# The positive part, the root and the square of an MLP shared out anew between ScalarE and VectorE

**Profiler page.** The page is one execution under the profiler, slowest core; times in us unless marked ns, Lnnn a source line. Parts: engine busy times, 40 slices in busy tenths (PEclk is TensorE's granted clock), DMA queues, the critical chain, the costliest instruction groups (busy, mean ns, idle before and its releaser), DMA issues. The chain is left out here.

```text
span 4667.0 us, 51197 instructions
## 1 busy us (share of the span) xinstructions
PE 4148.2 (89%) x20493; PEld 3512.8 (75%) x20493; DVE 2700.5 (58%) x3973; ACT 1548.0 (33%) x2205; POOL 680.5 (15%) x445
## 2 busy tenths in 40 slices
PE   7996696478988889999999998979999998879998
PEld 5885495356888889999998884558888884568886
DVE  3222676455978777577676534765444433766443
ACT  2221221322255556333233221634322111643221
POOL 0000000100146576333431100001001000001000
PEclk9998798788999999999999999989999999889999
DMA  3443000532467878999994541023223441113222
GB/s 107 147 144 119 1 1 31 152 112 100 130 203 257 296 259 306 328 343 329 313 342 165 165 143 63 21 91 108 99 99 100 151 141 60 45 64 126 98 92 72
DMA packets 325392, 691.41 MB, mean 148 GB/s; under 512 B 21763, under 2 KB 78595, under 8 KB 323884
## 3 DMA queue, kind: packets, MB, share of 16 engines
q1 hardware_dynamic: 267996, 506.82, 32.5%
q0 software_dynamic: 36864, 134.23, 8.5%
q10 hardware_dynamic: 20304, 47.19, 2.6%
HBM read 583.04 MB, written 105.14 MB: 147 GB/s over the span
## 5 line engine op out<-in xcount | busy, mean ns | idle before, releaser
L1825 DVE TENSOR_TENSOR pe_w_low<-pe_w_raw,pe_w_high 128x2048 fp32r<-128x2048 f32 x166 | 398.4, 2401 | 181.2 <-ACT pe_w_high L1741 180.3
L1741 ACT CAST pe_w_high<-pe_w_raw 128x2048 fp32r<-128x2048 f32 x166 | 314.3, 1895 | 553.7 <-DMA pe_w_raw<-in_peer_v 216.9
L1631 PE MATMUL ps<-xn_p_high,pe_w_high 128*128 128x384 f32 (+1 forms) x1152 | 412.3, 358 | 48.1 <-DVE pe_w_low L1825 48.1
L1631 PE MATMUL ps<-xn_p_high,pe_w_low 128*128 128x384 f32 (+1 forms) x1152 | 401.5, 348 | 0.0
L1631 PE MATMUL ps<-xn_p_low,pe_w_high 128*128 128x384 f32 (+1 forms) x1152 | 400.9, 348 | 0.0
L2764 ACT CAST tail_w_high<-tail_w_raw 128x2048 fp32r<-128x2048 f32 (+2 forms) x120 | 215.8, 1805 | 505.2 <-DMA tail_w_raw<-in_w_in 212.1
L1661 PE MATMUL ps<-pe_far_hidden_high,pe_w_high 128*128 128x384 f32 x1024 | 346.5, 338 | 21.8 <-DVE pe_near_hl L1951 21.7
L2773 DVE TENSOR_TENSOR tail_w_low<-tail_w_raw,tail_w_high 128x2048 fp32r<-128x2048 f32 (+2 forms) x120 | 258.8, 2160 | 184.0 <-ACT tail_w_high L2764 184.0
L1661 PE MATMUL ps<-pe_near_hl,pe_w_high 128*128 128x384 f32 x1024 | 344.6, 336 | 0.0
L1661 PE MATMUL ps<-pe_far_hidden_high,pe_w_low 128*128 128x384 f32 x1024 | 344.5, 336 | 0.0
L1631 PEld LDWEIGHTS ps<-xn_p_high,pe_w_high 128*128 128x128 f32 x1152 | 224.5, 195 | 55.9 <-DVE pe_w_low L1825 50.8
(11 more groups left out here) (608 smaller groups left out, 9725.8 us busy)
## 6 DMA issues: line engine op xcount, KB each, us to landing
pe_w_raw<-in_peer_uT SPq DMA_DIRECT2D x64, 1024.0 KB
pe_w_raw<-in_peer_v SPq DMA_DIRECT2D x64, 1024.0 KB
in_w<-in_w_in SPq DMA_DIRECT2D x34, 1024.0 KB, 5.7
tail_w_raw<-in_w_up SPq DMA_DIRECT2D x32, 1024.0 KB, 5.4
tail_w_raw<-in_w_down SPq DMA_DIRECT2D x32, 1024.0 KB, 5.0
pe_w_raw<-in_w_in SPq DMA_DIRECT2D x28, 1024.0 KB
tail_w_raw<-in_w_in SPq DMA_DIRECT2D x28, 1024.0 KB, 5.1
dram_peer_hidden<-pe_rings_r ACTq DMA_DIRECT2D x64, 384.0 KB
```

Source lines behind the costliest of these rows:

```text
L1631: last = pe.matmul(ps[:, q, 0:n], w[:, s, at], xp[:, 4 * i + c, 0:n], start=(i == 0 and c == 0 and p == 0), stop=(i == 1 and c == 3 and p ...
L1741: act.copy(ring.flat(hi, u), ring.flat(raw, u)).then_inc(w_hi, 1)
L1825: dve.tensor_tensor(ring.flat(lo, u), ring.flat(raw, u), ring.flat(hi, u).bitcast(F32), ALU.subtract).then_inc(w_lo, 1)
```

**Timings so far.**

- median of 3 runs: 4676.57 us (4676.27 to 4679.47)
- profiled execution: 4668.84 us
- its span in the profile: 4667.0 us
- TensorE matmul, busy: 4148.2 us (89%)
- VectorE, busy: 2700.5 us (58%)
- ScalarE, busy: 1548.0 us (33%)
- GpSimd, busy: 680.5 us (15%)
- mean granted TensorE clock: 0.942

**Task.**

```python
def rmsnorm_2(x, g):
    xf = x.astype(jnp.float32)
    y = xf * lax.rsqrt(jnp.mean(xf * xf, axis=-1, keepdims=True) + EPS)
    return (y * g.astype(jnp.float32)).astype(x.dtype)
...
        h = rmsnorm_2(x, norm_mlp_g[l])
        x = x + jnp.square(jax.nn.relu(h @ w_up[l])) @ w_down[l]
```

**Change tried.** Before, ScalarE wrote the positive part of the bank into `r`, and VectorE multiplied `r` by `rstd` and then squared it. After, VectorE writes max(bank, 0) times `rstd` into `r` in one step, and ScalarE squares `r`. The semaphore `raised`, which frees the bank for TensorE, is now raised by VectorE.

```diff
--- before.py
+++ after.py
@@ -3377,14 +3377,9 @@
                         continue
                     for q in range(OUTS):
                         c = OUTS * j + q
-                        yield start(u) + 10.9 * (q + 1) / 4 + 0.3
-                        done(act, u, q)
-                        if j == 0:
-                            if q == 0:
-                                act.wait_ge(norm.pooled[0], NC_D)
-                        else:
-                            act.wait_ge(h_lo, c - OUTS + 1)
-                        act.activation(r[:, q, :], ps[:, 4 * (n % 2) + q, :], ACT.Relu).then_inc(raised, 1)
+                        yield max(start(u) + 10.9 * (q + 1) / 4 + 1.6, t_norm + 9.5)
+                        act.wait_ge(raised, c + 1)
+                        act.activation(r[:, q, :], r[:, q, :], ACT.Square).then_inc(scaled, 1)
 
             def hidden_high():
                 for n, u in enumerate(groups):
@@ -3394,7 +3389,7 @@
                     for q in range(OUTS):
                         c = OUTS * j + q
                         yield max(start(u) + 10.9 * (q + 1) / 4 + 3.0, t_norm + 11.0)
-                        act.wait_ge(scaled, 2 * c + 2)
+                        act.wait_ge(scaled, c + 1)
                         act.copy(hh[:, j // 2 % 2, OUTS * (j % 2) + q, :], r[:, q, :]).then_inc(h_hi, 1)
             tracks = [flow.split_high(act, early), sigmoids(), merged_high(), norm.high(act), norm.squares(act),
                       norm.roots_act(act, t_norm), hidden(), hidden_high()]
@@ -3457,13 +3452,13 @@
                         continue
                     for q in range(OUTS):
                         c = OUTS * j + q
-                        yield max(start(u) + 10.9 * (q + 1) / 4 + 1.5, t_norm + 9.0)
+                        yield max(start(u) + 10.9 * (q + 1) / 4 + 0.3, t_norm + 9.0)
                         if c == 0:
                             dve.wait_ge(norm.done, 1)
-                        dve.wait_ge(raised, c + 1)
-                        dve.tensor_tensor(r[:, q, :], r[:, q, :], rstd[:, :], ALU.mult).then_inc(scaled, 1)
-                        dve.wait_ge(scaled, 2 * c + 1)
-                        dve.tensor_tensor(r[:, q, :], r[:, q, :], r[:, q, :], ALU.mult).then_inc(scaled, 1)
+                        done(dve, u, q)
+                        if j >= 1:
+                            dve.wait_ge(h_lo, c - OUTS + 1)
+                        dve.scalar_tensor_tensor(r[:, q, :], ps[:, 4 * (n % 2) + q, :], 0.0, rstd[:, :], ALU.max, ALU.mult).then_inc(raised, 1)
 
             def hidden_low():
                 for n, u in enumerate(groups):
```

**Effect.** Run time stayed within half a per cent, down by 0.28%.

In the comparison that followed the prediction the changed kernel took 4660.41 us as the median of 6 runs (4657.64 to 4671.19), and the kernel before 4676.42 us (4669.91 to 4679.47, 6 runs). The medians stand 16 us or 0.3% apart. The ratio of the comparison is 0.9972 with a 95% interval of 0.996 to 0.9985; it is not the ratio of the medians (0.9966) and answers to 13 us, as do the means of the runs, 4661.9 and 4674.8 us.

The account below looks back on a forecast made before the run. The prediction took TensorE to bound the MLPs of both layers, so VectorE's 44 us less and ScalarE's shorter square summed to 0 us on the path. It forecast 4676.5 us, with a range of 4671 to 4682.

Parts of the forecast that it names:

- TensorE bounds the MLPs: In both layers' MLPs TensorE is busy 44.0 of 44 us and 132.0 of 132 at granted clock 1.00; its matmuls stay unchanged.
- The merged step takes 0.69 us and removes one of 0.69 us, 44 us of VectorE in all: VectorE in both MLPs: one 0.69 us step fewer per feature tile, 64 x 0.69 = 44 us, off the path.
- ScalarE's square takes 0.53 us in place of 0.60: ScalarE in the MLPs: squaring takes 4.27 / 8 = 0.53 us where its step took 0.60, off the path.
- The banks come free about 18 us before they are needed, and the hidden tiles are in time: First MLP group: VectorE frees banks near 3244 to 3246, next needed about 3264.6; hidden tiles come about 0.7 us earlier.
- The weight split is not late: Slower case, held unlikely: VectorE's split behind its bank wait, 2 us late in each of 16 up groups, giving 4709 us.
- The sum is 0 us on the path: All terms in the MLPs together change the path that sets the end by 0 us, give or take the runs' spread.
- 4676.5 us, 4671 to 4682, give or take the spread of the runs: Whole kernel's forecast time and range; chances 0.02 faster by over 0.2%, 0.95 within 0.2%, 0.03 slower by over 0.2%.

**Why the prediction was right or wrong.**

Main cause of the measured outcome: the change takes work off VectorE beside a TensorE that never stops in the MLPs, so it shortens nothing, and the 16 us between the two medians of six runs are a difference between executions that did not come back. In eight profiled executions of five kernels the first MLP takes 349.0 to 349.1 us and the second 348.3 to 348.4 us, whether VectorE has one, two or three steps for each hidden tile and whichever engine frees the bank. What differs is the time ahead of the first MLP, 3215 to 3229 us in the same eight, in code that all of them share. Of the six runs behind the median of 4660 us only the slowest, 4671.19 us, has a trace. The kernel before took 4649 to 4692 us in 35 runs on one chip. Repeated on two chips, with 12 runs each, the changed kernel stood at 0.9997 (0.9978 to 1.0016) and 1.0018 (1.0002 to 1.0034) of the kernel before, and a copy of the kernel before at 0.9996 (0.9979 to 1.0013). All 30 runs of the changed kernel have a mean of 4671.8 us, and all 76 of the kernel before and its copy 4672.6 us: a difference of -0.8 us, plus or minus 4.5 (1.96 standard errors, with the runs taken as independent). Without the first six of each it is +1.8, plus or minus 5.0.

Point by point:

- "TensorE bounds the MLPs": right. It was busy in every microsecond of the windows before and after, at a granted clock of 1.00, and the traces list no wait of it there. The Trainium skill, in "Perfetto Trace Analysis", section "Identifying the Most-Contended Engine", warns that the busy share of matmuls does not tell how close a kernel is to its limit. Here the share was used for less, to see that TensorE never waits, and the equal 349 us under one, two and three steps of VectorE bear that out.
- "The merged step takes 0.69 us and removes one of 0.69 us, 44 us of VectorE in all": right. It measured 0.691 us, and VectorE's busy time fell by 46.6 us. The Trainium skill, in "VectorE: DVE Perf Modes", section on the errata of instructions that read SBUF, gives (N + 151) / 0.96 ns for a float32 operation on two tensors, 691 ns at N = 512; the trace has 0.691 us for the merged step as well, although one of its operands lies in PSUM.
- "ScalarE's square takes 0.53 us in place of 0.60": mis-sized. It took 0.632 us, longer than the positive part from the bank (0.599 us). The 0.53 us came from dividing a merged row of eight squares, 4.27 us from start to end, by eight. The row of that line in the kernel before has 0.613 us for one of them, and eight of these would be 4.90 us if they did not overlap:

```profile
L161 ACT ACTIVATE ng_sq<-home_resid x8: 612/613/629, 4637.9 to 4641.6; 128x512 f32<-128x512 f32 x8
```

  So the division gave about the distance of starts (3.7 us over seven) and not the duration of one. ScalarE was idle for more than half of the MLP, and the 64 x 0.03 us cost nothing.
- "The banks come free about 18 us before they are needed, and the hidden tiles are in time": right, with 20 us measured. The first bank was taken at 3242.0 us, 18.1 us behind the start of the MLP; in the kernel before it was read at 3236.2 us, 14.8 us behind its start and before the root was there. That the hidden tiles would come 0.7 us earlier held for the first of a steady group (0.8 us, by the start of its copy to the high part) and was too low for the last (3.2 us); neither was waited for.
- "The weight split is not late": right. It ended 5.7 us before its unit started.
- "The sum is 0 us on the path": right for the path, by the equal lengths of the MLPs.
- "4676.5 us, 4671 to 4682, give or take the spread of the runs": this is the step that failed. Level and width came from three runs of before, 4676.27 to 4679.47 us. In 35 runs the same kernel had a standard deviation of 9.3 us and a median of 4673 us. Of medians of six runs, drawn at random from the 70 later runs of the kernel before and its copy, 34% lie outside 4671 to 4682 us. The chance of 0.95 for within 0.2% was too high for the same reason: 0.2% is 9.4 us, one standard deviation of a single run, and medians of six and six from these 70 runs are more than 9.4 us apart in 12% of the draws. The spread alone does not explain the miss, though: the middle 95% of such medians reach from 4665 to 4681 us, so a range of the right width would have missed 4660.41 us as well.

What stays open: 16 us or more between two such medians came up in only 0.6% of these draws (0.8% when each run drawn was put back), and one median of six at or below 4660.41 us in 0.1%. So the first comparison was either a rare draw, or something that went with its occasion, as the chip or the time at which the runs were made. No run tells these two apart. The traces speak against a gain in the MLPs, but those of the changed kernel are of runs of 4664.8 to 4671.2 us, and none is of a run near 4660 us. That the edit shortens the kernel by a steady 16 us anywhere, in the earlier stages by its place in the instruction streams for instance, is excluded by the two repetitions, for the two chips on which they ran.

**What to carry to other kernels.**

Three runs that agree within about 3 us do not say how wide a kernel scatters; in this one, 35 runs spread over 43 us, and two intervals that claimed a difference (0.9972 and 1.0018) had opposite signs for the same pair of kernels. When a change acts in one stage, measure that stage by the starts of its first and last product: here this is good to 0.1 us, where the whole time is good to 10. And TensorE, which never waited in this stage at its upper clock, gained nothing from lighter work beside it.

**What the runs showed of the hardware that was not expected.**

- The scatter is not spread evenly. Two MLPs of 349 and 348 us, with the DMA engines 25 to 30% busy in windows inside them, agree within 0.1 us over eight executions; a part of the expert stage of about 560 us, with the DMA engines 93% busy (from 1930 to 2500 us of the kernel before), takes from 551.8 to 574.1 us. That memory traffic near its limit is the reason is what the waits suggest (136.6 against 160.2 us for the gates); no run lightened the traffic to show it.
- The granted clock differs between executions of the same program. With its two levels (1.2 and 2.4 GHz), the mean of 0.942 in the profiled execution of before stands for 2 x 0.058 x 4667 = 541 us at the lower one, and 0.938 in the changed kernel's for 2 x 0.062 x 4669 = 579 us, each an estimate good to about 5 us, as the means are rounded. Between 500 and 1092 us it was 0.83 and 0.82, between 1092 and 2560 us 0.97 and 0.96, and in the MLPs 1.00 in both. The 38 us more at the lower clock came with a span that was only 2.4 us longer. The Trainium skill, in "TensorE: Matmul & The Clock Gate", Part 1, says that the number of slow matmuls at a kernel's start varies between runs of one kernel. In these two traces the first 500 us have the same 0.92, and the difference lies behind them. Over 130 runs the mean was 0.936 to 0.944, and its loose tie to the time (correlation -0.55) says that it is not the whole of the scatter.
- Squaring a tile of 512 in SBUF took ScalarE 0.632 us, and the positive part of one in PSUM 0.599 us. The Trainium skill, in "ScalarE: Activation LUTs", section "What ACT_TABLE_LOAD costs", gives 186 ns + 0.833 ns per element for an ACTIVATE with immediate scale and bias, which is 612 ns; the two measured values lie on either side of it, and the squares of the final norm, 0.613 us, on it.
